# Weight pairs loaded in four quarters, and another order of ScalarE's copies

## What was changed

A pair is loaded in four quarters of 256 KB (A22, A11, A12, A21) in place of two units of 512 KB, and each load waits for its own quarter's last reader: A22 for its low part, A11 for the first product, A12 for the fourth, A21 for the fifth. `raw_in` then counts two loads per pair and slot. On ScalarE the high parts S1 and S2 are made before that of S3 with A22, and both stand behind the second seed; VectorE's waits for them follow.

```diff
+SPLIT0, _ = starts([(n, NPAIRS[n] // 2 - 1 if n in NPAIRS else 0) for n, _, _ in STAGES])
...
+                        sp.wait_ge(w_lo_made, U0[name] + u - 2)
+                        sp.dma_start(block_of(w_raw, s, 3), up[:, BLOCK:2 * BLOCK]).then_inc(raw_in[2 * s + 1], 16)
+                        sp.wait_ge(pair_used, 6 * (g - 2) + 1)
+                        sp.dma_start(block_of(w_raw, s, 0), gate[:, 0:BLOCK]).then_inc(raw_in[2 * s], 16)
                         sp.wait_ge(pair_used, 6 * (g - 2) + 4)
-                        sp.dma_start(w_raw[:, 2 * s * UNIT:(2 * s + 1) * UNIT], gate).then_inc(raw_in[2 * s], 16)
+                        sp.dma_start(block_of(w_raw, s, 1), gate[:, BLOCK:2 * BLOCK]).then_inc(raw_in[2 * s], 16)
                         sp.wait_ge(pair_used, 6 * (g - 2) + 5)
-                        sp.dma_start(w_raw[:, (2 * s + 1) * UNIT:(2 * s + 2) * UNIT], up).then_inc(raw_in[2 * s + 1], 16)
+                        sp.dma_start(block_of(w_raw, s, 2), up[:, 0:BLOCK]).then_inc(raw_in[2 * s + 1], 16)
...
                         high_a(0, 0, 0)
+                        high_s12(0, 0)
                         high_s3(0, 0)
-                        high_s12(0, 0)
                         high_s4(0, 0)
...
                             high_a(p + 1, 1 - s, it + s)
-                            high_s3(p + 1, 1 - s)
                         seed(p, s, "Z", "Y", 3)
...
                             high_s12(p + 1, 1 - s)
+                            high_s3(p + 1, 1 - s)
                             high_s4(p + 1, 1 - s)
...
                 def low_s12(p, s):
-                    dve.wait_ge(pair_hi, 3 * (PAIR0[name] + p) + 3)
+                    dve.wait_ge(pair_hi, 3 * (PAIR0[name] + p) + 2)
...
                 def low_a22(p, s):
                     if p >= 2:
                         dve.wait_ge(w_used, U0[name] + n0 + 2 * p - 2)
+                    dve.wait_ge(pair_hi, 3 * (PAIR0[name] + p) + 3)
```

More of the change, by code:

```diff
@@ L1620, in split @@
                     return
-                act.wait_ge(raw_in[slot], 16 * (q + 1))
+                act.wait_ge(raw_in[slot], 16 * (q + 1 + SPLIT0[name]))
                 if not (isinstance(q, int) and q == 0):
@@ L1665, in high_a @@
                     u = U0[name] + n0 + 2 * p
-                    act.wait_ge(raw_in[2 * s], 16 * ((U0[name] + n0) // RING + turn + 1))
+                    act.wait_ge(raw_in[2 * s], 16 * ((U0[name] + n0) // RING + SPLIT0[name] + 2 * turn + 1))
                     if p == 0:
@@ L2365, in sums @@
                             for slot in (2 * s, 2 * s + 1):
-                                dve.wait_ge(raw_in[slot], 16 * ((U0[name] + n0) // RING + turn + 1))
+                                dve.wait_ge(raw_in[slot], 16 * ((U0[name] + n0) // RING + SPLIT0[name] + 2 * turn + 1))
                             if p == 0:
```

## The program it belongs to

```python
def swiglu_ffn_2(x, w_gate, w_up, w_down):
    return (jax.nn.silu(x @ w_gate) * (x @ w_up)) @ w_down
```

## The kernel as it stood

| what | value |
|---|---|
| the profiled execution's time | 2743.0 us |
| its span | 2741.1 us |
| TensorE matmul busy | 2691.6 us (98%) |
| VectorE busy | 1829.4 us (67%) |
| ScalarE busy | 1294.7 us (47%) |
| mean granted clock of TensorE | 0.994 of full |
| mean busy share of the DMA engines, q1 | 29.4% |
| from 1470 to 1649 us (pairs of `gu2`): TensorE, VectorE, ScalarE busy | 177.36, 147.16, 95.01 of 179 us |
| the same stretch: granted clock, DMA share | 1.00, 0.35 |

### Its profile

How to read it: one execution, slowest core, us unless ns; L and a number is a source line. 1 busy time by engine, 2 the same in 40 slices (tenths; PEclk the granted TensorE clock), 3 DMA queues, 4 the chain that set the end, 5 groups by cost and what they waited for, 6 DMA issues and landing times.

```text
span 2741.1 us, 53376 instructions
## 1 busy us (share of the span) xinstructions
PE 2691.6 (98%) x22432; PEld 2566.5 (94%) x22432; DVE 1829.4 (67%) x2650; ACT 1294.7 (47%) x2052; POOL 239.4 (9%) x212
## 2 busy tenths in 40 slices
PE   8999999999999999999999999999999999999998
PEld 8976998999999999997899999999999987999998
DVE  6776753788626888348869884338886367598843
ACT  4465524555524555246754553225554246455531
POOL 0010201000000000018810000000000000100000
PEclk9999999999999999999999999999999999999999
DMA  6320331223332233321113333342333342123332
GB/s 211 107 76 18 117 115 47 85 86 108 116 101 78 93 105 114 101 91 55 47 55 93 105 106 111 97 150 90 108 109 116 93 134 90 55 88 108 109 110 74
DMA packets 76267, 265.10 MB, mean 97 GB/s; under 512 B 8389, under 2 KB 10565, under 8 KB 75777
## 3 DMA queue, kind: packets, MB, share of 16 engines
q1 hardware_dynamic: 69408, 248.93, 29.4%
q10 hardware_dynamic: 5632, 8.39, 0.8%
q0 software_dynamic: 992, 4.42, 0.5%
HBM read 253.29 MB, written 8.42 MB: 95 GB/s over the span
## 4 chain that ended last, share of the span: by engine, by line
PE 87%; DVE 5%; ACT 3%; DMA 2%; issue 2%; POOL 1%; DVEq 0%; SPq 0%; POOLq 0%; ACTq 0%
PE bank L650 47%; PE bank L816 28%; PE bank L705 2%; DMA w_raw<-in_w_gu 2%; DVE bank L3015 1%; PE bank L770 1%; DVE w_lo L2272 1%; POOL c_acc L3288 1%; PE bank L1467 1%; PE bank L1546 1%; ACT w_hi L1625 1%; PE bank L1385 1%; PE bank L994 1%; PE bank L1566 1%; PE bank L1121 1%
## 5 line engine op out<-in xcount | busy, mean ns | idle before, releaser
L2272 DVE TENSOR_TENSOR w_lo<-w_raw,w_hi 128x1024 fp32r<-128x1024 f32 (+1 forms) x296 | 358.0, 1213 | 351.2 <-ACT w_hi L1625 184.5
L816 PE MATMUL bank<-t_hl,w_hi 128*128 128x256 f32 x2752 | 526.4, 280 | 10.1 <-issue 7.6
L816 PEld LDWEIGHTS bank<-t_hl,w_hi 128*128 128x128 f32 x2752 | 439.7, 188 | 14.8 <-issue 14.2
L1625 ACT ACTIVATE w_hi<-w_raw 128x1024 fp32r<-128x1024 f32 (+1 forms) x296 | 298.0, 1023 | 237.3 <-PE bank L650 157.5
L650 PE MATMUL bank<-h_hi,w_hi 128*128 128x256 f32 x1936 | 389.0, 282 | 12.5 <-DVE w_lo L2272 12.0
L650 PE MATMUL bank<-t_hl,w_hi 128*128 128x256 f32 x2128 | 387.2, 281 | 0.0
L650 PE MATMUL bank<-h_hi,w_lo 128*128 128x256 f32 x1936 | 379.9, 278 | 0.0
L650 PE MATMUL bank<-h_lo,w_hi 128*128 128x256 f32 x1936 | 379.9, 278 | 0.0
L816 PE MATMUL bank<-t_hl,wx 128*128 128x256 f32 x1720 | 353.4, 278 | 0.0
L650 PE MATMUL bank<-t_hl,w_lo 128*128 128x256 f32 x1672 | 333.2, 281 | 0.0
L816 PE MATMUL bank<-t_hl,w_lo 128*128 128x256 f32 x1720 | 324.8, 278 | 0.0
(11 more groups left out here) (394 smaller groups left out, 4611.1 us busy)
## 6 DMA issues: line engine op xcount, KB each, us to landing
w_raw<-in_w_gu SPq DMA_DIRECT2D x220, 512.0 KB, 3.6
w_raw<-in_w_dn SPq DMA_DIRECT2D x80, 512.0 KB, 3.6
w_raw<-in_w_dn SPq DMA_DIRECT2D x40, 384.0 KB, 3.2
w_raw<-in_w_pw SPq DMA_DIRECT2D x24, 512.0 KB, 3.6
w_raw<-in_w_in SPq DMA_DIRECT2D x22, 512.0 KB, 4.6
w_raw<-in_w_xkv SPq DMA_DIRECT2D x16, 512.0 KB, 3.5
w_raw<-in_w_kv SPq DMA_DIRECT2D x16, 512.0 KB, 3.5
stick_qkv<-t ACTq DMA_DIRECT2D x24, 256.0 KB, 2.0
```

What stands on the lines that cost most here:

```text
L816: last = nc.tensor.matmul(pair_bank(s, which), w[:, i * P:(i + 1) * P], o, start=start and i == 0 and m == 0, stop=stop and i == 3 and m = ...
L1625: nc.scalar.activation(w_hi[:, at:at + n], w_raw[:, at:at + n], ACT.Copy).then_inc(w_hi_made, 1)
L2272: V.tensor_tensor(w_lo[:, at:at + n], w_raw[:, at:at + n], w_hi[:, at:at + n].bitcast(f32), sub).then_inc(w_lo_made, 1)
```

## Measured

The kernel now needs 1.2% less time.

The changed kernel takes 2710.1 us, the median of 22 runs (2687.69 to 2731.93); the kernel before, run beside it, takes 2741.32 us (22 runs, 2724.29 to 2750.37). The ratio is 0.9877, with a 95% interval of 0.9858 to 0.9895. By the medians over all runs it is 0.9886. The gain is more than three times the 9.5 us that were forecast. The profiled execution took 2687.69 us, the fastest of the 22, so its trace shows more gain (55.2 us of span) than the medians do (31.2 us).

What follows compares the result with a forecast made beforehand. It took TensorE to bound the stages of pairs, so only its waits could be won: 7.6 us and 1.9 us, sum 9.5 us, with 0 us for the split loads, giving 2735 us, range 2714 to 2746 us.

Steps and rivals of the forecast that it cites:

- the 9.5 us that were forecast: Stages of pairs: 7.6 us of waits at the first pairs plus 1.9 us of short seed waits go.
- TensorE is busy for 177.36 of 179 us, so only its few waits can be won there.: Stage `gu2`: TensorE bounds the kernel in the stages of pairs, leaving only its few waits to gain.
- The five long stops: First pairs of the five stages: waits of 1.5 us, 7.6 us together, go with S3's high part behind the seed.
- eight of the 35 short stops, with 1.9 us: Eight short waits for the seed's copy of a bank, 1.9 us, with the same cause as the five.
- The split loads: 0 us.: VectorE's 94.5 us wait before S1 mostly goes, but TensorE doesn't wait for it in steady pairs: 0 us.
- S3's high part later than before: ScalarE makes it some 2 us later; its low part follows the next top sums, so nothing waits.
- The rival, that a last quarter landing late would give 2785 us: Last quarter lands about 1 us later, half a microsecond on some 80 pairs; slower by over 1%: chance 0.05.
- The low end: 2714 us, allowing for the 20 us by which runs of the kernel before differ among themselves.

## Review

### Why the prediction was wrong, and what of it was right

The main cause of the measured outcome: the change removed the stops of TensorE ahead of the product of S3 (40 stops, 17.7 us in the trace before), and with them went most of a slow rhythm of TensorE's matmuls, one every 117.8 ns in place of 113.3. In the kernels traced that rhythm begins only behind a stop of TensorE and can last to the end of the next stage. In the two traces, whose spans differ by 55.2 us, the stops account for 15.6 us and the rhythm for 38.5 us. The medians differ by 31.2 us; if the stops were the same in the runs without a trace, an estimate is 15.6 us for them and about half for the rhythm.

- **"TensorE is busy for 177.36 of 179 us, so only its few waits can be won there." Wrong, and the step that failed.** It took the busy time of TensorE as fixed work. With the same 22432 matmuls it fell from 2691.6 to 2644.6 us. With all stops removed from the pairs the kernel took 2684.96 us; with five stops of 0.25 us given back, 2713.54 us: 1.2 us of stops, 28.6 us of time. The busy share was 98% before and after and says nothing of this. The Trainium skill (Perfetto Trace Analysis, "Identifying the Most-Contended Engine") warns that matmul busy time is a bad measure of how near a kernel is to its limit; the trace agrees, with 98% in both. One of the two measures that it names instead, the busy share of the weight loads, was 94% in both as well; the other, the arithmetic done over the time taken, rises with the shorter time, as the matmuls are the same.
- **The waits: 9.5 us forecast, 15.6 us measured.** The five long stops were read rightly, with the right cause: ScalarE made the high part of the next pair's S3 ahead of the second seed, its copy of the bank that the product of the present S3 adds to. With ScalarE's order alone changed, none of the 40 stops was left. By distances from start to start the five are 8.8 us and not 7.6 us. The view of the waits listed only eight of the 35 short stops, with 1.9 us, where the distances give 35 stops and 8.9 us; a stop that ends before the matmul ahead of it is shown as done doesn't count as idle there. Against that, 2.1 us came back as two stops at the second pair of each stage, which the prediction did not see: with the seed early, VectorE's low part of A11 and its sums of the banks of the first pair came late there.
- **"The split loads: 0 us." Wrong.** VectorE's wait for the loads did vanish (94.5 to 2.4 us). The prediction held that TensorE doesn't wait for VectorE there. It overlooked that VectorE's sum S3 fed the high part that stood ahead of the seed, so a late load did reach TensorE. With the loads alone split and ScalarE's order left as it was, all 35 short stops went and the kernel ran in 2693.46 to 2708.99 us four times and 2749 us twice. The gains of the two halves don't add, since each alone removes the same 35. The loads alone took 2702.92 us by the median of six runs, ScalarE's order alone 2721.96 us by that of seven, both together 2710.1 us: that the order adds to the loads isn't shown.
- **S3's high part later than before.** The prediction held that nothing would wait for it; no stop of the kernel after stands ahead of the product of S3 or waits for that high part.
- **The rival, that a last quarter landing late would give 2785 us, didn't occur:** a quarter landed in 2.9 us.
- **The range, 2714 to 2746 us.** The measured 2710.1 us lies 3.9 us below it, and the outcome, faster by over 1%, had been given a chance of 0.11. The low end allowed for the 20 us by which runs of the kernel before differed, without asking what they were. The changed kernel's 22 runs lie in groups at about 2688, 2697 to 2702, 2710 to 2712, 2718 to 2723 and 2730 to 2732 us, some 10.5 us apart. One stage at the slow rhythm with its down stage costs 10.2 to 11.5 us in the traces, so the groups fit none to four stages turned; that reading of the untraced runs is inferred from the distances.

What decides whether a stop turns the rhythm stays open. It isn't a fair throw at each stop, as first held: 20 stops of 0.74 us, added ahead of the seventh product by a wait for ScalarE, all left it fast. For the stops of about a quarter of a microsecond ahead of A11 the outcome went with the length to a few nanoseconds: 8 of 8 stops of 0.241 to 0.242 us and 4 of 4 of 0.248 us turned it slow, while those of 0.244, 0.245 (twice) and 0.250 us left it fast. Whether the length decides there, or something that goes along with it, isn't shown. It isn't the length alone everywhere: stops of 1.76 us were followed by the fast rhythm five times in one execution of the kernel before and by the slow one five times in one with the split loads alone. Nor is it the clock, granted at 1.00 at both rhythms, or the share of the transfers, which in the kernel with five short stops was 0.37 in a fast stretch and 0.34 and 0.35 in slow ones.

### What to carry to other kernels

Count an engine's instructions in equal stretches of time, not only its busy time: if a saturated TensorE gets through 172 matmuls where elsewhere it gets through 179 of the same kind, there is time to be had that no wait shows. Look then for short stops ahead of the place where the count drops, by start-to-start distances; here a stop of a quarter of a microsecond cost up to some 11 us behind it. And where runs of a kernel differ by 1% and more, in even steps, ask which stages have two speeds before taking the spread for noise.

### What the runs showed of the hardware

TensorE ran the same stream of weight loads and matmuls of 256 columns at two steady distances, 113.3 and 117.8 ns, at the full granted clock (1.00 in the stretches above). Behind most stops up to some six matmuls were 114 to 124 ns apart before one of the two settled. Within the pairs and the unbroken matmuls behind them no change from one to the other was found away from a stop in any of the traces taken. The Trainium skill (TensorE: Matmul & The Clock Gate, "Back-to-back issue gap") says that the distance in such a stream is set by weight load and matmul together and gives 81 ns for 128 columns and 131 ns for 512; both distances here lie between these, and that there can be two for one shape is shown by these runs alone.
